# Ten column units of an input projection, taken in pairs by halves with seven products in place of eight

**Profiler page.** The page is one execution under the profiler, slowest core; times in us unless marked ns, Lnnn a source line. Parts: engine busy times, 40 slices in busy tenths (PEclk is TensorE's granted clock), DMA queues, the critical chain, the costliest instruction groups (busy, mean ns, idle before and its releaser), DMA issues.

```text
span 1282.0 us, 12133 instructions
## 1 busy us (share of the span) xinstructions
PE 1099.2 (86%) x5326; PEld 689.5 (54%) x5326; DVE 261.5 (20%) x596; ACT 177.8 (14%) x347; POOL 16.3 (1%) x50
## 2 busy tenths in 40 slices
PE   7899999999775565755655799999999989999997
PEld 4789988855321222312121244444888658888643
DVE  4334343523200000000000141101552320000000
ACT  2223326001000000000000021111323010000000
POOL 1000000000000000000000010000000000000000
PEclk9999999998986877868778899999999999999999
DMA  9733336757999999999999994334323444543200
GB/s 344 223 131 99 132 132 221 300 217 318 428 429 428 427 428 427 428 429 427 427 428 422 387 375 165 132 131 166 130 90 108 132 131 148 175 153 131 99 17 16
DMA packets 89807, 318.31 MB, mean 248 GB/s; under 512 B 8852, under 2 KB 34568, under 8 KB 79000
## 3 DMA queue, kind: packets, MB, share of 16 engines
q1 hardware_dynamic: 81840, 314.58, 62.8%
q10 hardware_dynamic: 7912, 2.92, 0.9%
HBM read 316.44 MB, written 1.05 MB: 248 GB/s over the span
## 4 chain that ended last, share of the span: by engine, by line
PE 70%; DMA 24%; SPq 2%; ACTq 2%; DVE 1%; ACT 1%; issue 0%; POOL 0%; POOLq 0%
DMA arena<-in_w_gate 23%; PE bank L1119 12%; PE bank L565 11%; PE bank L574 11%; PE bank L748 5%; PE bank L741 5%; PE bank L819 5%; PE bank L1008 4%; PE bank L1100 2%; PE bank L729 2%; SPq L328 2%; ACTq L1185 1%; PE bank L610 1%; DMA ring<-in_w_down 1%; PE bank L661 1%; PE bank L969 1%
## 5 line engine op out<-in xcount | busy, mean ns | idle before, releaser
L819 PE MATMUL bank<-arena 128*32 128x512 f32 x336 | 125.8, 732 | 52.3 <-DMA ring<-in_w_up 52.3
L565 PE MATMUL bank<-arena,ring 128*128 128x256 f32 (+1 forms) x704 | 158.1, 385 | 5.0 <-ACT arena L1171 5.0
L1119 PE MATMUL bank<-arena,ring 128*128 128x256 f32 x704 | 153.9, 382 | 0.9 <-DVE arena L1438 0.9
L565 PEld LDWEIGHTS bank<-arena,ring 128*128 128x128 f32 x704 | 134.0, 192 | 27.1 <-issue 6.7
L1119 PEld LDWEIGHTS bank<-arena,ring 128*128 128x128 f32 x704 | 134.9, 192 | 19.8 <-DVE arena L1438 1.2
L574 PE MATMUL bank<-ring,arena 128*128 128x512 f32 x320 | 138.8, 592 | 0.0
L819 PE MATMUL bank<-ring,arena 128*32 128x512 f32 x448 | 125.8, 726 | 0.0
L819 PE MATMUL bank<-extra,arena 128*32 128x512 f32 x112 | 61.2, 710 | 62.6 <-DMA arena<-in_w_gate 62.6
L574 PEld LDWEIGHTS bank<-ring,arena 128*128 128x128 f32 x320 | 60.2, 190 | 73.3 <-issue 73.2
L857 PE MATMUL bank<-arena 128*32 128x512 f32 x224 | 62.2, 718 | 37.8 <-DMA arena<-in_w_down 37.3
L819 PEld LDWEIGHTS bank<-arena 128*32 128x32 f32 x336 | 30.7, 132 | 98.6 <-issue 98.6
(11 more groups left out here) (310 smaller groups left out, 982.2 us busy)
## 6 DMA issues: line engine op xcount, KB each, us to landing
ring<-in_w_in SPq DMA_DIRECT2D x26, 2048.0 KB, 12.7
ring<-in_w_gate SPq DMA_DIRECT2D x16, 2048.0 KB, 40.1
arena<-in_w_up SPq DMA_DIRECT2D x16, 2048.0 KB, 35.2
ring<-in_w_up SPq DMA_DIRECT2D x16, 2048.0 KB, 44.6
arena<-in_w_down SPq DMA_DIRECT2D x14, 2048.0 KB, 35.9
ring<-in_w_down SPq DMA_DIRECT2D x14, 2048.0 KB, 40.0
extra<-in_w_gate SPq DMA_DIRECT2D x8, 2048.0 KB, 35.1
arena<-in_w_gate SPq DMA_DIRECT2D x8, 2048.0 KB, 48.1
```

The lines of the kernel that those rows point to most:

```text
L565: last = mm(b[:, 0:n], w3(s, KC)[:, k, m * P:(m + 1) * P], hn[:, k, lo:lo + n], start=(k == 0), stop=(k == KC - 1))
L819: last = mm(bank[b][e * CAP:(e + 1) * CAP, :], main.xgT[:, k, e * CAP:(e + 1) * CAP], w[e][:, k, :], start=(k == 0), stop=(k == KC - 1))
L1119: last = mm(b[:, q * T:(q + 1) * T], w3(su, 2 * KC)[:, KC * q + k, (c % 2) * P:(c % 2 + 1) * P], hn2[:, k, :], start=(k == 0), stop=(k == ...
```

**Timings so far.**

| what | value |
|---|---|
| measured time, median of 3 (lowest to highest) | 1284.58 us (1283.84 to 1285.49) |
| the profiled execution's own time | 1284.01 us |
| its span in the profile | 1282.0 us |
| TensorE busy with products, share of the span | 1099.2 us, 86% |
| VectorE busy | 261.5 us, 20% |
| ScalarE busy | 177.8 us, 14% |
| TensorE on the chain that ended last | 70% |
| DMA on the chain that ended last | 24% |

**Task.**

```python
def second_block(x, positions, norm1_g, w_in, ...):
    for l in range(DEPTH):
        h = rmsnorm_2(x, norm1_g[l])
        proj = h @ w_in[l]
        qkv = proj[..., :QKV_COLS].reshape(B, S, 3, N_DIL, ATTN_HEADS_PER_GROUP, HEAD_DIM)
        uv = proj[..., QKV_COLS:QKV_COLS + 2 * SGU_WIDTH]
        gate_a = jax.nn.sigmoid(proj[..., QKV_COLS + 2 * SGU_WIDTH:QKV_COLS + 2 * SGU_WIDTH + D_MODEL])
        gate_b = jax.nn.sigmoid(proj[..., QKV_COLS + 2 * SGU_WIDTH + D_MODEL:])
        # per dilated group: q, k = partial_rope(...); attention of q, k, v
        # sgu = spatial_gating(uv, ...)
        # merged = gate_a * (attn @ w_proj_attn) + gate_b * (sgu @ w_proj_sgu)
        # x = x + merged @ w_out; then the feed-forward layer and its residual
    return rmsnorm_2(x, final_g)
```

**Change tried.** Units 1 to 10 are taken as five pairs. In a pair, the input is split in quarters by token tile and inner half (a11, a12, a21, a22), the two units in quarters by inner half and unit (b11, b12, b21, b22). Seven products of quarters (four instruction pairs each) are formed from sums of quarters, in the order 1, 5, 6, 2, 7, 3, 4. VectorE makes the sums: four of the weights per pair (T1 to T4, each 128x2048, two of them written over the weights in the ring, two in the buffer `extra`), and four of the rows (each 128x512) ahead of pairs 0, 3 and 4. Further sums are had by adding into PSUM: ScalarE copies two banks per pair ("held"), VectorE adds two (`cross`). The rotations, the turning and the reordered rows are placed anew among this. In the experts' overflow branch, some semaphores are merged.

```diff
+PAIRS = 5
+PAIR_PRODUCTS = (1, 5, 6, 2, 7, 3, 4)
+PAIR_SUMS = ["S0", "T1 0", "T3 0", "T2 0", "T4 0"] + [
+    name for p in range(1, PAIRS) for name in [f"T1 {p}"] + ([f"S{p}"] if p >= 3 else []) +
+    [f"T3 {p}", f"T2 {p}", f"T4 {p}"]]
+ROWS_OF = ["S0", "S0", "S0", "S3", "S4"]
+def summed(name):
+    return PAIR_SUMS.index(name) + 1
+def paired(p, i):
+    return B1_OUTS + 2 + len(PAIR_PRODUCTS) * p + PAIR_PRODUCTS.index(i) + 1
...
     if n < 11:
-        return "projected", B1_OUTS + 2 * (n + 1)
+        return "projected", paired((n - 1) // 2, 4) if n else B1_OUTS + 2
     if n < 15:
-        return "projected", B1_OUTS + 22 + 4 * (n - 10)
+        return "projected", paired(PAIRS - 1, 4) + 4 * (n - 10)
...
+        rowsums = gate.rearrange("p c t -> p (c t)")[:, KC * T:2 * KC * T].rearrange("p (i k t) -> p i k t", i=4, k=4)
+        t1, t2 = (extra[:, 2048 * q:2048 * q + 2048].rearrange("p (k n) -> p k n", k=4) for q in range(2))
+        PAIR_BANK = {"A": 1, "B": 3, "C": 0, "D": 2}
+        def pair_weights(p):
+            lo, hi = (w3(B2_SLOTS[(1 + 2 * p + q) % RING], KC) for q in range(2))
+            return lo[:, 0:4, :], hi[:, 0:4, :], lo[:, 4:8, :], hi[:, 4:8, :]
...
+        fifth_rows = PTb[:, 512:1024]
...
                     col += keys
                 last.then_inc(S("scores"), 1)
-            for n in range(11):
-                if n in (7, 9):
-                    pe.wait_ge(S("classed"), 1 if n == 7 else 2)
-                if n:
-                    project_rows(take2(n), tiles, hn2c if n in (7, 8) else hn2)
-                if n == 1:
+            def pair_product(p, i, lhs, rhs, name, start):
+                b = bank[PAIR_BANK[name]]
+                for k in range(4):
+                    last = mm(b[:, :], lhs[:, k, :], rhs[:, k, :], start=(start and k == 0), stop=(k == 3),
+                              skip_group_check=True)
+                last.then_inc(S("projected"), 1)
+            for p in range(PAIRS):
+                lo = 1 + 2 * p
+                take2(lo)
+                take2(lo + 1)
+                b11, b12, b21, b22 = pair_weights(p)
+                a = hn2c if p == 3 else hn2
+                if p >= 3:
+                    pe.wait_ge(S("classed"), p - 2)
+                pe.wait_ge(S("evac"), n_out[0] - 3 if p else n_out[0] - 2)
+                pair_product(p, 1, a[:, 0:4, 0:P], b11, "A", True)
+                pe.wait_ge(S("halves_summed"), max(summed(f"T1 {p}"), summed(ROWS_OF[p])))
+                pe.wait_ge(S("evac"), n_out[0] - 2)
+                pair_product(p, 5, rowsums[:, 0], t1, "D", True)
+                pe.wait_ge(S("halves_summed"), summed(f"T2 {p}"))
+                pe.wait_ge(S("held"), 2 * p + 1)
+                pair_product(p, 6, rowsums[:, 1], t2, "B", False)
+                if p == 0:
                     pe.wait_ge(S("s_diag"), 2)
                     for t in range(NT):
                         last = mm(bank[7][:, t * P:(t + 1) * P], ones[:, :], s_diag[:, t, :], start=True, stop=True)
                     last.then_inc(S("s_spread"), 1)
-                if n == 2:
-                    pe.wait_ge(S("classed"), 1)
-                if 1 <= n <= 6:
-                    turn_qk(n - 1)
-                if n == 9:
+                    turn_qk(0)
+                elif p == 3:
+                    turn_qk(5)
+                elif p < 3:
+                    if p == 1:
+                        pe.wait_ge(S("classed"), 1)
+                    turn_qk(lo - 2)
+                    turn_qk(lo - 1)
+                pair_product(p, 2, a[:, 4:8, 0:P], b21, "A", False)
+                pe.wait_ge(S("crossed"), 2 * p + 1)
+                pair_product(p, 7, rowsums[:, 2], b12, "B", False)
+                if p == PAIRS - 1:
                     pe.wait_ge(S("ws_masked"), 1)
                     pe.wait_ge(S("qk_copied"), 12)
                     for g in range(SG):
...
+                pe.wait_ge(S("crossed"), 2 * p + 2)
+                pe.wait_ge(S("halves_summed"), summed(f"T4 {p}"))
+                pair_product(p, 4, a[:, 4:8, P:T], b21, "B", False)
+                n_out[0] += 4
...
-            for n in range(6):
-                for t in range(NT):
-                    if n >= 2:
-                        act.wait_ge(S("qk_turned"), 2 * (n - 1))
-                    act.wait_ge(S("row_scale"), t + 1)
-                    evac(qk[n % 2][:, t, :], ACT.Copy, scale=stat[:, 120 + t:121 + t])
-                if n >= 1:
+            for t in range(NT):
+                act.wait_ge(S("row_scale"), t + 1)
+                evac(qk[0][:, t, :], ACT.Copy, scale=stat[:, 120 + t:121 + t])
+            def pair_evac(p, name):
+                n, t = 1 + 2 * p + (name in "CD"), int(name in "BD")
+                if 2 <= n < 6:
+                    act.wait_ge(S("qk_turned"), 2 * (n - 1))
+                if name == "D":
+                    act.wait_ge(S("crossed"), 2 * p + 2)
+                else:
+                    act.wait_ge(S("projected"), paired(p, {"A": 2, "B": 4, "C": 3}[name]))
+                src = fifth_rows if name == "D" else bank[PAIR_BANK[name]][:, :]
+                if n < 6:
+                    ins = A_(qk[n % 2][:, t, :], src, ACT.Copy, scale=stat[:, 120 + t:121 + t])
+                elif n < 9:
+                    ins = A_(vv[:, t, 512 * (n - 6):512 * (n - 6) + 512], src, ACT.Copy,
+                             scale=1.0 if n > 6 else stat[:, 120 + t:121 + t])
+                else:
+                    ins = A_(uv[:, t, 512 * (n - 9):512 * (n - 9) + 512], src, ACT.Gelu)
+                n_out[0] += 1
+                ins.then_inc(S("evac"), 1)
+            def pair(p):
+                act.wait_ge(S("evac"), n_out[0])
+                act.wait_ge(S("projected"), paired(p, 1))
+                A_(bank[PAIR_BANK["B"]][:, :], bank[PAIR_BANK["A"]][:, :], ACT.Copy).then_inc(S("held"), 1)
+                act.wait_ge(S("projected"), paired(p, 5))
+                A_(fifth_rows, bank[PAIR_BANK["D"]][:, :], ACT.Copy).then_inc(S("held"), 1)
+                for n in ((0,), (1, 2), (3, 4), (5,), ())[p]:
                     for t in range(NT):
-                        copy_turned_qk(n - 1, t)
-            for g in range(NG):
-                for t in range(NT):
-                    evac(vv[:, t, 512 * g:512 * g + 512], ACT.Copy, scale=1.0 if g else stat[:, 120 + t:121 + t])
-                if g == 0:
-                    for t in range(NT):
-                        copy_turned_qk(5, t)
+                        copy_turned_qk(n, t)
+                for name in "ADCB":
+                    pair_evac(p, name)
+            for p in range(4):
+                pair(p)
             act.wait_ge(S("x2_ready"), NT)
             act.dma_start(wsr.rearrange("p (g t) -> p g t", g=SG), A["w_spatial_2"][0].rearrange("g t s -> t g s")) \
                 .then_inc(S("ws_loaded"), 16)
             act.wait_ge(S("qk_turned"), 12)
             act.dma_start(lngb[:, 0:512], A["sgu_ln_g_2"].partition_broadcast(P).rearrange("p a b -> p (a b)")).then_inc(S("ln_loaded"), 16)
             act.dma_start(lngb[:, 512:1024], A["sgu_ln_b_2"].partition_broadcast(P).rearrange("p a b -> p (a b)")).then_inc(S("ln_loaded"), 16)
-            for u in range(2):
-                for t in range(NT):
-                    evac(uv[:, t, 512 * u:512 * u + 512], ACT.Gelu)
+            pair(4)
...
@@ -1892,6 +1980,42 @@
             for t in range(NT):
                 hold(1, t).then_inc(S("y_added"), 1)
             scale_half(1, ("raw_turned", 3), "raw_done")
+            def sum_rows(a):
+                a11, a12, a21, a22 = a[:, 0:4, 0:P], a[:, 4:8, 0:P], a[:, 0:4, P:T], a[:, 4:8, P:T]
+                link(v.tensor_tensor(rowsums[:, 0], a21, a22, ALU.add))
+                link(v.tensor_tensor(rowsums[:, 1], rowsums[:, 0], a11, ALU.subtract))
+                v.tensor_tensor(rowsums[:, 2], a11, a21, ALU.subtract)
+                v.tensor_tensor(rowsums[:, 3], a12, rowsums[:, 1], ALU.subtract).then_inc(S("halves_summed"), 1)
+            def weights_landed(p):
+                for n in (1 + 2 * p, 2 + 2 * p):
+                    dve.wait_ge(S(f"landed{B2_SLOTS[n % RING]}"), LANDED2[n])
+            def sum1(p):
+                b11, b12, b21, b22 = pair_weights(p)
+                v.tensor_tensor(t1, b12, b11, ALU.subtract).then_inc(S("halves_summed"), 1)
+            def sum3(p):
+                b11, b12, b21, b22 = pair_weights(p)
+                v.tensor_tensor(b12, b22, b12, ALU.subtract).then_inc(S("halves_summed"), 1)
+            def sum2(p):
+                b11, b12, b21, b22 = pair_weights(p)
+                dve.wait_ge(S("halves_summed"), summed(f"T1 {p}"))
+                v.tensor_tensor(t2, b22, t1, ALU.subtract).then_inc(S("halves_summed"), 1)
+            def sum4(p):
+                b11, b12, b21, b22 = pair_weights(p)
+                dve.wait_ge(S("halves_summed"), summed(f"T2 {p}"))
```

(95 more changed lines are left out.)

**Predicted.** The prediction took TensorE to bound the kernel where the change acts, with the added VectorE and ScalarE work mostly hidden. From 1284.6 us it took 17.4 us for 20 products saved and added 1.8 us of waits: 1269.0 us, range 1266.5 to 1274.0.

**Effect.** New time over old: 0.9872, so faster.

The kernel after takes 1268.43 us (median of four runs, 1267.83 to 1268.65); the kernel before, run beside it, 1284.82 us. The ratio is 0.9872, with a 95% interval of 0.9855 to 0.9889: 16.4 us faster, 0.6 us from the predicted time.

The account below looks back on a forecast made before the run.

Parts of the forecast that it names:

- The saving of 17.4 us: Units 1 to 10 on TensorE: five pairs save 20 products at 0.869 us each, 17.4 us, all on the path setting the end.
- The price of a weight sum: VectorE, sums within SBUF: 2048 columns take about 2.3 us by slope from 425 ns (256) and 692 ns (512).
- VectorE has the room: VectorE in the pairs: 9.2 us of weight sums per 24.3 us pair fit; later T1, T2 are ready before products 5, 6.
- The tight place: Pair 0: first rotation ends at 762.5 us, TensorE stands at the first turning at about 761.5, waiting about 1 us.
- The total: Whole kernel: 1284.6 - 17.4 + 1.8 = 1269.0 us; faster by over 0.2% has chance 0.93.
- The term added back: TensorE waits in the pairs: pair 0's first turning plus a few short ones at product boundaries, 1.5 to 2 us in all.
- The strongest way to the other side: Every pair: sums cost twice, TensorE waits some 4 us, clock falls; 20 to 25 us lost, about 1290 us; slower: chance 0.05.

**Why the prediction was right.**

The main cause of the gain is that TensorE does 20 products of 128x128x512 fewer in a stage that it bounds: the stage went from 146.12 to 129.48 us. With a useless eighth product of quarters (four of the 20) put back in each of the five pairs, and all the new sums left in place, the kernel took 1285.37 us, level with the kernel before (1284.57 beside it, ratio 1.0006, 0.9996 to 1.0016); the stage grew by 17.12 us, 3.42 for each product put back.

- **The saving of 17.4 us.** Right, with a size off by a little: a product of quarters is 3.43 us from start to start, so five are 17.2. The prediction divided a unit's 13.90 us by 16; that length includes the tail of the last instruction, and from the start of a unit to that of the turning behind it are 13.74 us in the kernel before:

```profile
765.71 13.90 PE L574 MATMUL bank<-ring,arena 128*128 128x512 f32 x32
779.45 1.04 PE L993 MATMUL bank<-ident,arena 128*128 128x128 f32 x8
```

- **The price of a weight sum, about 2.3 us by slope from shorter ones.** Right: 2.28 to 2.29 us.
- **VectorE has the room, and after pair 0 each sum is ready in time.** Right. In the kernel after, no product waits for a sum; T2, the sum of weights that product 6 reads, is ready in the five pairs between 2.9 us (pair 4) and 6.3 us (pair 2) ahead of product 6. With the sums cut to 8 of 2048 columns, and VectorE's work in the stage from 80.2 to 38.7 us, the stage became only 0.53 us shorter, of which 0.47 are the one wait at the rotation.
- **The tight place is the first rotation in pair 0, a wait of about 1 us; 1.5 to 2 us to be added back in all.** The place was right and the size was too large. The wait is 0.30 us, 0.47 with the overlap that it takes away: the rotation ended at 762.26 us, where 762.5 was put, and TensorE came to it at 762.01, where about 761.5 was put (in this execution it began the stage 0.44 us later). The trace shows no short waits at product boundaries. What is added back in the stage is 17.17 - 16.64 = 0.5 us.
- **The total, 1269.0 against 1268.43 us.** The term added back was about 1.3 us too large and the saving 0.2 us too large, which would put the kernel some 1.1 us below the forecast; it came out 0.6 below. The kernel before took 0.2 us more than the forecast reckoned from (1284.82 against 1284.6), and the gain of 16.4 us is 0.2 less than the stage's 16.64. The parts outside the stage differ by more than that in the profiled executions (0.4 us ahead of it, and 0.8 behind it, most of that in one short stretch at a granted clock of 0.50 where the kernel before had 1.00), so the nearness is partly chance.
- **The strongest way to the other side: sums at twice the price, 20 to 25 us lost, about 1290 us.** The sums took what was put, so this did not come about; as a mechanism it is right and was priced too low. With each sum made twice the kernel took 1298.74 us, 30 us more than after. TensorE waited 22 us, and the slower clock behind the longest waits took another 9.6 us; the forecast named the fall of the clock, but some 4 us of waiting in each of five pairs are 20 of its 20 to 25 us and left at most 5 for it.

The kernel thus gains 16.4 us, but with less room on VectorE than its share of the stage suggests (80.2 of 129.5 us busy). Making every sum twice adds 45 us, with which VectorE's work would still be shorter than the stage, and yet it costs almost twice the gain. What counts is how long ahead of its product each sum is ready.

**What to carry to other kernels.**

Where TensorE runs float32 products without a gap at the full clock, as here, seven products for eight can give the eighth back nearly whole (16.6 of 17.2 us in this stage), provided that another engine has the sums ready in time. Before such a change, write down for each sum when it is ready and when its product asks for it, with all else that stands in the same queue (rotations, masks, reordered rows); the busy share does not tell. Here margins of 2.9 to 6.3 us were enough; where doubled sums overran them, the longer waits were paid for twice, in the wait and in the slower clock behind it.

**What the runs showed of the hardware.**

The clock's fall behind waits of TensorE was dearer than expected. In the kernel with doubled sums, the stretches after the waits of 3.45, 4.08 and twice 4.38 us ran at a granted clock of 0.68, 0.50, 0.53 and 0.68, that is in part or wholly at the lower of the two levels, 1.2 GHz in place of 2.4; after waits of 1.73 and 2.19 us a product of quarters kept its length to 0.10 us. Two waits of the same 4.38 us cost 3.14 us in one case and 1.80 in the other, and a wait of 2.79 us behind the stage left the eight instructions after it at a granted clock of 0.50 in the kernel after (1.97 us) and of 1.00 in the kernel before (1.09 us). The windows behind the four waits:

```profile
761.30:766.60 5.30, 5.29 (x9) 2.27 (x10) 4.72 (x20) 0.00 (x0) 0.00 (x0) 0.68 0.83 310
...
800.60:804.10 3.50, 3.50 (x17) 3.50 (x18) 0.55 (x1) 2.22 (x12) 0.00 (x0) 0.50 0.02 5
...
858.03:864.60 6.57, 6.57 (x8) 2.68 (x9) 3.95 (x13) 0.00 (x0) 0.00 (x0) 0.53 0.22 77
890.63:895.90 5.27, 5.27 (x9) 2.23 (x10) 0.00 (x0) 0.00 (x0) 1.10 (x1) 0.68 0.89 326
```

The Trainium skill, "TensorE: Matmul & The Clock Gate", section "HAM oscillation — how this bites in real kernels", tells of waits for DMA between bursts of products that send the clock back to its lower level, so that the next burst starts slow; these rows agree, for waits for VectorE.

VectorE's float32 sums over the same memory did not slow the products down: an instruction of the new products has a median of 592 ns while VectorE was busy for 80.2 of 129.5 us, and the same 592 ns with the sums cut to 8 columns and in the kernel before.
